# Stick breaking's value projection as a third seven-block product, and the third sum's low parts made by GpSimd

## The edit

The values of stick breaking (sb_v, 1024 columns) become a third seven-block product, placed right after lstm_z; the two plain slabs of sb_v disappear, and ScalarE writes the four quarters of the result into sb_v. The first slab of the output projection (even_out0) moves ahead of sb_z. In all three products the low parts of the third sum (T3) are made by GpSimd between those of B21 and B22, no longer by VectorE. The order of the gates on ScalarE and VectorE is spread over the third product.

```diff
-    sevens = [Seven(name, w_ab, (3 + at) * D) for at, name in enumerate(("lstm_o", "lstm_z"))]
+    sevens = [Seven(name, w_ab, at) for name, at in (("lstm_o", 3 * D), ("lstm_z", 4 * D), ("sb_v", at_b + 2 * D))]
     for half in range(2):
-        for at, name in enumerate(("sb_q", "sb_k", "sb_v")):
+        for at, name in enumerate(("sb_q", "sb_k")):
             slab(name, w_ab, at_b + at * D + half * NCOL)
             if half == at == 0:
                 slabs.extend(sevens)
+    slab("even_out0", W["w_out_ab_2"], 0)
     for i in range(2):
         slab("sb_z", w_ab, at_b + 3 * D + i * NCOL)
-        slab("even_out0", W["w_out_ab_2"], i * NCOL)
+    slab("even_out0", W["w_out_ab_2"], NCOL)
...
-        maker = "plain" if kind == "plain" or p in (B21, B22) else "seven"
+        maker = "plain" if kind == "plain" or p in (B21, T3, B22) else "seven"
...
-        for s, kept_at in zip(sevens, (0, 14336)):
+        for s, kept_at in zip(sevens, (0, 14336, 0)):
...
                 for k in range(4):
+                    if at >= 2:
+                        wait_lo(sp, sevens[at - 2].first_of(T4) + k)
                     sp.dma_start(s.kept[:, k, :], s.sources[4 * T1 + k]).then_inc(own_loaded[k], 16)
...
-                for p in (B21, B22):
+                for p in (B21, T3, B22):
                     for k in range(4):
                         b = s.first_of(p) + k
                         pool.wait_ge(hi_ready, b + 1)
                         rest(b).then_inc(lo_ready, 1)
...
-                    act.activation(gate_tmp[:, n % 4, :], src, func, scale=r_).then_inc(sem_, 1)
+                    dst = gate_tmp[:, n % 4, :] if done else sb_v[i][:, tokens, :]
+                    act.activation(dst, src, func, scale=r_).then_inc(sem_, 1)
...
             gate(z_, 1, ACT.Silu, ya_ready)
+            prepared_to(v_, B11, 3)
+            gate(z_, 2, ACT.Silu, ya_ready)
+            prepared_to(v_, T1, 3)
+            gate(z_, 3, ACT.Silu, ya_ready)
+            prepared_to(v_, T2, 3)
+            b_from_a(v_)
+            prepared_to(v_, B21, 3)
+            own_from_c(v_)
+            prepared_to(v_, T3, 3)
+            prepared_to(v_, B22, 3)
+            gate(v_, 0, ACT.Copy, None)
+            prepared_to(v_, T4, 3)
+            gate(v_, 1, ACT.Copy, None)
             k0 = by_name["sb_k"][0]
             prepare(k0.first + 3)
-            gate(z_, 2, ACT.Silu, ya_ready)
+            gate(v_, 2, ACT.Copy, None)
             prepare(k0.first + 7)
-            gate(z_, 3, ACT.Silu, ya_ready)
+            gate(v_, 3, ACT.Copy, None)
             prepare(k0.first + KD)
...
             own_from_b(z_)
-            rests(z_, T4, 4)
-            for quarter in (1, 2, 3):
-                gated_quarter(z_, quarter)
+            rests(v_, B11, 3)
+            gated_quarter(z_, 1)
+            rests(v_, T1, 3)
+            gated_quarter(z_, 2)
+            rests(v_, T2, 3)
+            gated_quarter(z_, 3)
+            rests(v_, B21, 3)
+            rests(v_, T3, 3)
+            c_from_b(v_)
+            rests(v_, B22, 3)
+            rests(v_, T4, 3)
+            own_from_b(v_)
+            rests(v_, T4, 4)
...
             slab(by_name["sb_k"][0], "features", before=ya_tiles)
-            slab(by_name["sb_v"][0], "tokens")
             pe.wait_ge(aux_ready, AUX_AT["ya"] + KD)
...
-                if u % 16 == 0:
-                    pe.wait_ge(proj_free, by_name["sb_v"][half].end)
+                if u == 0:
+                    pe.wait_ge(own_out, 2 * len(sevens))
+                    pe.wait_ge(proj_free, sevens[-1].end)
```

More of the change, by code:

```diff
@@ L440, in two_blocks @@
         lstm_h, gate_tmp = view(4096, MT, D), view(16384, 4, SEQ)
-        for s, kept_at in zip(sevens, (0, 14336)):
+        for s, kept_at in zip(sevens, (0, 14336, 0)):
             s.kept, s.held, s.own = view(kept_at, 4, NCOL), view(10240, 4, NCOL), view(2048, 2, NCOL)
-        head_squares_at = (12288, 13312, 0, 1024)
+        head_squares_at = (12288, 13312, 3072, 12288)
         s_hi, s_lo = [[t[:, at:at + 2, :].rearrange("p a (b t) -> p (a b) t", t=2 * P) for t in pair for at in (0, 2)]
@@ L1375, in gate @@
                     n = n0 + m
-                    if n >= 4:
+                    if done and n >= 4:
                         act.wait_ge(done, n - 3)
-                    tokens = (0, 2, 0, 2)[quarter] + m
+                    tokens, i = (0, 2, 0, 2)[quarter] + m, (0, 1, 1, 0)[quarter]
                     r_ = (even_r, even_r_neg, even_r_neg, even_r)[quarter][:, tokens:tokens + 1]
@@ L1402, in head_squares @@
                 return ins
-            o_, z_ = sevens
+            o_, z_, v_ = sevens
             for k in range(4):
@@ L1447, in _ @@
             ahead(by_name["sb_k"][0])
-            ahead(by_name["sb_v"][0])
             def log_terms(u):
@@ L1472, in weights_copied @@
                 act.copy(sb_at[:, u % 2, 0:nk], work[:, 2, 0:nk]).then_inc(sb_at_ready, 1)
[L1474 to L1477, removed]
             def gates(i):
@@ L1487, in gates @@
                 act.preload_act_table_set("natural_log_exp_and_others")
-            sb_values_copied(0)
             act.preload_act_table_set("natural_log_exp_and_others")
@@ L1503, in _ @@
                 for s, j in beside[i]:
-                    if j == s.n - 1 and s is by_name["sb_v"][1]:
-                        sb_values_copied(1)
-                    elif j == s.n - 1 and s.name == "sb_z":
+                    if j == s.n - 1 and s.name == "sb_z":
                         gates(by_name["sb_z"].index(s))
```

## What the kernel has to compute

```python
def even_layer(x, pre_g, post_g, w_in, conv_w, b_i, b_f, hn_g, w_out):
    h = rmsnorm_2(x, pre_g)
    u = h @ w_in.astype(jnp.float32)
    qa, ka, va, oa, za, ia, fa, qb, kb, vb, zb = split_cols(u, EVEN_SPLITS)
    ...
    ha = mlstm(qa.reshape(hs), ka.reshape(hs), va.reshape(hs), ig, lf)
    ha = jax.nn.sigmoid(oa) * ha
    ya = head_norm(ha, hn_g, A_HEADS) * jax.nn.silu(za)
    hb = stick_breaking(heads(qb), heads(kb), heads(vb))
    ...
    yb = hb * jax.nn.silu(zb)
    y = jnp.concatenate([ya, yb], axis=-1) @ w_out.astype(jnp.float32)

def stick_breaking(q, k, v):            # q, k, v: (1, 8, 512, 128)
    for blk in range(S // SB_BLOCK):    # four blocks of 128 queries
        ...
        z = jnp.einsum('bhqd,bhkd->bhqk', q[:, :, q0:q1], k[:, :, :q1]) * scale
        log_1mb = jnp.where(mask, jax.nn.log_sigmoid(-z), 0.0)
        after = lax.cumsum(log_1mb, axis=3, reverse=True) - log_1mb
        A = jnp.where(mask, jnp.exp(jax.nn.log_sigmoid(z) + after), 0.0)
        outs.append(jnp.einsum('bhqk,bhkd->bhqd', A, v[:, :, :q1]))
```

## Where the time went without the edit

| what | value |
|---|---|
| time, median of 3 runs | 1907.04 us (1907.01 to 1908.03) |
| the profiled execution's own time | 1908.93 us |
| its span | 1907.0 us |
| TensorE matmul busy | 1894.2 us, 99% |
| VectorE / ScalarE / GpSimd busy | 928.6 / 862.2 / 1056.1 us |
| chain that ended last, share of TensorE | 96% |

### Profiler output for the unedited kernel

The page is one execution under the profiler, slowest core; times in us unless marked ns, Lnnn a source line. Parts: engine busy times, 40 slices in busy tenths (PEclk is TensorE's granted clock), DMA queues, the critical chain, the costliest instruction groups (busy, mean ns, idle before and its releaser), DMA issues.

```text
span 1907.0 us, 25268 instructions
## 1 busy us (share of the span) xinstructions
PE 1894.2 (99%) x9058; PEld 1590.6 (83%) x9058; DVE 928.6 (49%) x1384; ACT 862.2 (45%) x1673; POOL 1056.1 (55%) x1297
## 2 busy tenths in 40 slices
PE   8999999999999999999999999999999999999998
PEld 7878888898888988888889888888888889888887
DVE  3431321441123397788647854874466545024652
ACT  5522443423333554554455543374456546333332
POOL 5732644443464598788745733366344465545572
PEclk9999999999999999999999999999999999999999
DMA  6341433232233432333142321663222242322331
GB/s 228 108 111 42 135 83 89 73 93 67 78 111 100 144 100 89 111 103 123 62 133 77 103 76 45 157 175 101 56 77 73 72 140 82 99 88 89 100 116 51
DMA packets 103564, 188.66 MB, mean 99 GB/s; under 512 B 10748, under 2 KB 16488, under 8 KB 103454
## 3 DMA queue, kind: packets, MB, share of 16 engines
q1 hardware_dynamic: 95380, 172.51, 30.6%
q10 hardware_dynamic: 5770, 10.49, 1.7%
q0 software_dynamic: 2304, 4.20, 1.3%
HBM read 181.12 MB, written 6.02 MB: 98 GB/s over the span
## 4 chain that ended last, share of the span: by engine, by line
PE 96%; DVE 1%; ACT 1%; DMA 0%; issue 0%; SPq 0%; POOL 0%; DVEq 0%; ACTq 0%
PE proj L2479 24%; PE proj L2480 24%; PE proj L2481 24%; PE work L2906 2%; PE work L2907 2%; PE work L2905 2%; PE work L2479 1%; PE work L2480 1%; PE proj L2628 1%; PE proj L2626 1%; PE proj L2627 1%; PE work L2481 1%; PE work L3067 1%; PE work L3048 1%; PE work L2652 1%; PE work L2855 1%
## 5 line engine op out<-in xcount | busy, mean ns | idle before, releaser
L768 POOL TENSOR_TENSOR w_lo<-w_raw,w_hi 128x256 fp32r<-128x256 f32 x1104 | 887.1, 837 | 736.4 <-ACT w_hi L834 736.0
L834 ACT CAST w_hi<-w_raw 128x512 fp32r<-128x512 f32 x568 | 334.9, 619 | 450.1 <-PE proj L2481 377.7
L2479 PE MATMUL proj<-act_hi,w_hi 128*128 128x512 f32 (+1 forms) x1312 | 495.9, 378 | 0.6 <-DVE arena L1860 0.3
L2481 PE MATMUL proj<-act_hi,w_lo 128*128 128x512 f32 (+1 forms) x1312 | 490.4, 374 | 0.0
L2480 PE MATMUL proj<-act_lo,w_hi 128*128 128x512 f32 (+1 forms) x1312 | 490.3, 374 | 0.0
L2479 PEld LDWEIGHTS proj<-act_hi,w_hi 128*128 128x128 f32 x1312 | 247.1, 188 | 45.0 <-DVE arena L1860 0.7
L2481 PEld LDWEIGHTS proj<-act_hi,w_lo 128*128 128x128 f32 x1312 | 247.0, 188 | 44.1
L2480 PEld LDWEIGHTS proj<-act_lo,w_hi 128*128 128x128 f32 x1312 | 247.2, 188 | 43.5 <-issue 0.5
L2479 PE MATMUL proj<-w_hi,act_hi 128*128 128x512 f32 x640 | 257.5, 402 | 0.1
L2481 PE MATMUL proj<-w_hi,act_lo 128*128 128x512 f32 x640 | 250.2, 391 | 0.0
L2480 PE MATMUL proj<-w_lo,act_hi 128*128 128x512 f32 x640 | 249.8, 390 | 0.0
(11 more groups left out here) (419 smaller groups left out, 2681.6 us busy)
## 6 DMA issues: line engine op xcount, KB each, us to landing
w_raw<-in_w_in SPq DMA_DIRECT2D x154, 256.0 KB, 2.7
w_raw<-in_w_in_ab SPq DMA_DIRECT2D x138, 256.0 KB, 2.7
w_raw<-in_w_mlp SPq DMA_DIRECT2D x72, 256.0 KB, 2.9
w_raw<-in_w_in_c SPq DMA_DIRECT2D x64, 256.0 KB, 2.7
arena<-in_w_mlp SPq DMA_DIRECT2D x28, 512.0 KB, 4.0
w_raw<-in_w_out_ab SPq DMA_DIRECT2D x32, 256.0 KB, 2.7
w_raw<-in_w_out_c SPq DMA_DIRECT2D x32, 256.0 KB, 2.7
w_raw<-in_w_o_gla SPq DMA_DIRECT2D x16, 256.0 KB, 2.8
```

Source lines behind the costliest of these rows:

```text
L768: ins = pool.tensor_tensor(w_lo[:, slot, c], raw_of(b)[:, c], w_hi[:, slot, c].bitcast(F32), ALU.subtract)
L834: act.copy(w_hi[:, b % RING, :], raw_of(b)).then_inc(hi_ready, 1)
L2479: pe.matmul(out_, a_hi, b_hi, start=first, stop=False)
L2481: return pe.matmul(out_, a_lo, b_hi, start=False, stop=last)
```

## On the chip

About level: a run takes 0.29% more time than it did.

The changed kernel takes 1912.43 us (median of 11 runs, 1910.33 to 1915.57), the kernel before 1906.72 us on the same chip. The ratio is 1.0029 (95% interval 1.002 to 1.0038): slower by 5.7 us, where 1905.0 was forecast.

A forecast was written before the change was run, and what follows sets the result against it. TensorE was taken to bound the stage, so only matmul count and new waits mattered. 1907.0 - 5.4 + 1.0 + 1.2 + 1.3 gave about 1905.1 us; predicted 1905.0 us, range 1901.4 to 1910.5.

The forecast's parts named there:

- The saving: Over the stage: 192 matmuls of sb_v's two plain slabs removed, 168 added; 24 fewer at 0.224 us save 5.4 us.
- GpSimd's twelve low parts in a row: In the three seven-block products: GpSimd's lead runs out where ScalarE's casts come late, delaying weight sums; 1 us allowed.
- the strongest way to a slower kernel: GpSimd's low parts and delayed weight sums stall all three products 3 us each: 1913 us; slower by over 0.2% given 0.19.
- The first scores' wait for the keys: At stick breaking's start: scores follow the keys at once and wait for the last key eviction plus signalling, 1.2 us.
- the third, the slack of the steps: In stick breaking's 35 steps: 48 blocks instead of 56 leave some units two blocks and no slack; 1 to 1.5 us.

## Looking back

### Why the prediction was wrong

The main cause of the measured 5.7 us is where slabs now end among the stick-breaking steps. A slab's result has to be evicted (copied out of its banks) before the next slab can use them. With 48 blocks in 35 steps, three slabs end in a step that holds a single block, two of these beside a 512-wide unit, and a fourth ends with the first of a step's two blocks. The banks of such a slab are evicted by VectorE or ScalarE, whose programs have that unit's own operations ahead of the eviction, and the next slab's first block needs the same banks at once. TensorE waited 3.1 us for the keys, 2.7 us for the two gates and 0.8 us for the output projection. What shows it is the changed kernel with the same blocks in the same order, three steps given one block more and three one less so that the slabs end in two-block steps: 1903.68 us in place of 1912.43, with those 6.6 us of waits down to the 0.3 behind the last step. The reverse holds as well, though less cleanly: the kernel before with one block less in its first step and one more in its last, so that all but its last slab end in one-block steps, was 4.3 us slower, with 2.7 us of eviction waits at three of these six ends and 1.5 us for a unit's weights held up by a gate. Where a slab ends is thus not all of it; what stands ahead of its eviction counts too.

The saving was forecast as 5.4 us, 24 matmuls fewer at 0.224 us, and it is real. The third product took 38.2 us (the matmuls of three products span 113.6 us, those of two 75.4). A plain slab took 21.8 us: with the second plain slab of values put ahead of the steps in the kernel before, the stretch from its last product to the first scores grew from 47.6 to 69.4 us. Two make 43.6.

GpSimd's twelve low parts in a row were forecast to cost 1 us and named as the strongest way to a slower kernel. They cost nothing: TensorE had no wait in the three products, and with these parts back on VectorE the kernel took 1912.70 us against 1912.43. The forecast took the duration of a low part, 1.9 us a block, from the two products of the kernel before, with VectorE busy for 77% of the time; over the three products it was 1.7, with VectorE busy for 66%. Whether VectorE is the reason was not tested.

The first scores' wait for the keys was forecast as 1.2 us and was 0.9.

The step of the forecast that failed is the third, the slack of the steps. It followed one chain, from a unit's scores to its weights, found 2.6 us of slack with three blocks between and nothing or less with two, and allowed 1 to 1.5 us. That chain cost 1.1 us, so the term was sized well. But it was taken for the whole price of a thinner cover. The steps carry a second dependence, the banks of the slabs themselves, and the forecast never asked in which step each slab ends after the blocks are spread anew. The wait for those banks, 6.6 us, stood in it as nothing. Before, 56 blocks in 35 steps put every slab's end on the second block of a two-block step, at every fifth step, and nothing of this could be seen: its only wait there was 0.5 us, for the copy of a unit's weights. The page "PSUM — Partial Sum Buffer" of the Trainium skill, section "Engine vs sequencer instructions", says that the queues of ScalarE, VectorE and GpSimd are strict FIFO. The trace agrees: the keys' eviction, whose slab was done at about 1421.5, started at 1424.83, straight behind the last operation on the unit.

The rest is the restart behind each wait, and the clock. By the idle times in the traces the sum is -5.4 + 0.9 + 1.1 + 6.6 - 0.5 (the wait that went) = +2.7 us. But a wait costs more than its idle time: matmuls in a row start 0.23 us apart and last 0.39 by the profile, which models their ends, and a wait takes this overlap away. Where 0.37 us of idle time is counted at 1383.82, the matmul starts 0.76 us after the one before it. The kernel before with both slabs of values ahead of its steps shows how much this is, since it has the same waits in the steps and no lower clock behind them. Its steps took 179.4 us, where those of the kernel before, less eight blocks, would take 192.8 - 21.8 = 171.0. Of these 8.4 us 6.9 are idle time; the other 1.5, by this estimate, are restarts. With them the sum is +4.2 us. The two runs of the changed kernel with a mean granted clock of 1.000 took 1910.33 and 1910.81 us, 3.6 and 4.1 above the kernel before.

In the profiled execution the matmuls from 1426.2 to 1429.6 us, behind the 3.1 us wait, started 0.43 us apart and not 0.23: eight such intervals cost 1.6 us. With them the sum is 5.8 us. The stage became longer by 5.8 us in the two traces, without the 0.3 us behind the last step, so the sum leaves some 0.3 us open. How many of the 11 executions paid this is not shown. Those with a mean granted clock of 0.997 have spans of 1913.3 and 1913.8 us, those with 1.000 1908.6 and 1909.0, but this mean also holds lower clock elsewhere: in the profiled execution it was 0.67 from 20 to 25 us too, and in that of the kernel before 0.77.

### What to carry to other kernels

When blocks of filler work are taken out of a pipelined loop, do not only ask whether the fewer blocks still cover the chain: list in which step each accumulation group now ends, what stands ahead of its eviction on the evicting engine, and how soon the next group wants the same banks. An even spread is not neutral; moving the slabs' ends into two-block steps was worth 8.7 us here, more than the 5.4 us that the algebra saved. The other remedy, an eviction placed ahead of the unit's operations in VectorE's program, was not tried. The page "Perfetto Trace Analysis" of the Trainium skill, section "Matmuls", wants matmul groups to rotate through banks so that an eviction overlaps the next group's matmuls; here every slab takes all four banks of its tensor, and the trace shows the 3.1 us that it costs when the eviction comes late.

### What was not expected of the hardware

The same 3.1 us wait was followed by a lower clock in two profiled executions and not in a third. The changed kernel behind its wait, in which the matmuls of 5 us are 21:

```profile
1426.00:1431.00 5.00, 5.00 (x21) 4.04 (x20) 3.00 (x9) 0.36 (x2) 1.42 (x2) 0.66 0.41 120
```

The changed kernel with the third low parts back on VectorE, behind the wait that ended at 1424.17:

```profile
1424.00:1429.00 5.00, 4.83 (x16) 3.86 (x17) 3.51 (x10) 0.60 (x2) 1.43 (x3) 0.66 0.48 141
```

The kernel before with both slabs of values ahead of its steps, behind the wait that ended at 1428.17:

```profile
1428.00:1433.00 5.00, 4.83 (x26) 4.18 (x27) 3.81 (x11) 1.45 (x4) 1.45 (x3) 1.00 0.49 143
```

So one wait of this length costs either itself alone or, by the timeline of the changed kernel, about half as much again; what decides it, three executions do not show. Nor is it shown that such waits widen the spread of a kernel's times: the changed kernel spread over 5.2 us in 11 runs, but the kernel before, which has no such wait, over 1.9 us in 11 runs and over 4.0 us in 23 others.
